# The seams between stages, and the causal corner, in a two-layer streaming encoder step

**Profile.** One profiled execution on the slowest core, in us unless ns is written; L12 is line 12 of the kernel. 1 busy time (PEld: TensorE's weight loads), 2 busy tenths in 40 slices (PEclk: granted clock), 3 DMA queues, 4 the chain that ended last, 5 costly groups with the idle time before them and its releaser, 6 DMA issues. The chain is left out here.

```text
span 3546.5 us, 45943 instructions
## 1 busy us (share of the span) xinstructions
PE 3209.0 (90%) x18420; PEld 2800.8 (79%) x18420; DVE 1239.5 (35%) x2002; ACT 630.9 (18%) x1290; POOL 1071.9 (30%) x525
## 2 busy tenths in 40 slices
PE   7998497588999999997999958997778999999999
PEld 6887375378999999996888847775467999999998
DVE  3000432753332233335505136663344232323323
ACT  3111222121000000002111115553312000000000
POOL 4340111442233332335355300000162332234330
PEclk9999555799999999999999979998989999999999
DMA  4221221421111111111222115326640111111111
GB/s 145 95 87 38 66 72 45 154 77 36 36 36 59 47 35 35 35 48 36 86 96 94 63 39 167 96 78 207 234 145 28 36 48 35 35 45 49 47 35 54
DMA packets 196299, 257.77 MB, mean 73 GB/s; under 512 B 35684, under 2 KB 132968, under 8 KB 196168
## 3 DMA queue, kind: packets, MB, share of 16 engines
q1 hardware_dynamic: 154936, 195.07, 17.5%
q10 hardware_dynamic: 40464, 59.81, 4.9%
q0 software_dynamic: 768, 1.05, 0.1%
HBM read 205.78 MB, written 50.65 MB: 72 GB/s over the span
## 5 line engine op out<-in xcount | busy, mean ns | idle before, releaser
L61 POOL TENSOR_TENSOR A_weights<-A_raw,g_one 128x1024 fp32r<-128x1024 f32 (+1 forms) x95 | 206.6, 2175 | 573.6 <-PE A_bank L951 323.4
L925 PE MATMUL A_bank<-A_xth,A_weights 128*128 128x384 f32 x1056 | 353.7, 335 | 0.0
L925 PE MATMUL B_bank<-B_xth,B_weights 128*128 128x384 f32 x1056 | 353.6, 335 | 0.0
L926 PE MATMUL A_bank<-A_xth,A_weights 128*128 128x384 f32 x1056 | 353.4, 335 | 0.0
L927 PE MATMUL A_bank<-A_xtl,A_weights 128*128 128x384 f32 x1056 | 353.3, 335 | 0.0
L927 PE MATMUL B_bank<-B_xtl,B_weights 128*128 128x384 f32 x1056 | 353.2, 335 | 0.0
L926 PE MATMUL B_bank<-B_xth,B_weights 128*128 128x384 f32 x1056 | 353.2, 334 | 0.0
L61 POOL TENSOR_TENSOR B_weights<-B_raw,g_one 128x1024 fp32r<-128x1024 f32 (+1 forms) x63 | 143.8, 2282 | 589.2 <-PE B_bank L951 323.4
L697 PE MATMUL A_bank<-A_weights,A_xth 128*128 128x512 f32 x720 | 283.4, 394 | 0.3 <-POOL A_weights L644 0.3
L698 PE MATMUL A_bank<-A_weights,A_xth 128*128 128x512 f32 x720 | 281.3, 391 | 0.0
L699 PE MATMUL A_bank<-A_weights,A_xtl 128*128 128x512 f32 x720 | 281.2, 391 | 0.0
(11 more groups left out here) (414 smaller groups left out, 6059.7 us busy)
## 6 DMA issues: line engine op xcount, KB each, us to landing
A_raw<-in_w_gu_dram SPq DMA_DIRECT2D x21, 1024.0 KB, 5.3
B_raw<-in_w_gu_dram SPq DMA_DIRECT2D x21, 1024.0 KB, 7.4
frun_v<-in_cache_v_dram SPq DMA_DIRECT2D x8, 2048.0 KB, 10.3
B_run_k<-in_cache_k_dram SPq DMA_DIRECT2D x7, 2048.0 KB, 9.6
qkvo<-w_in_hidden ACTq DMA_DIRECT2D x54, 256.0 KB, 2.0
w_in_raw<-in_w_in_a_dram SPq DMA_DIRECT2D x24, 512.0 KB, 3.6
A_raw<-in_w_down_dram SPq DMA_DIRECT2D x11, 1024.0 KB, 4.9
B_raw<-in_w_down_dram SPq DMA_DIRECT2D x11, 1024.0 KB
```

The source lines that it names most:

```text
L61: return pool.tensor_tensor(out, in_, ones, ALU.mult)
L925: pe.matmul(out, h[:, f, k], xth[:, k, thirds[j]], start=(k == 0), stop=False)
L926: pe.matmul(out, l[:, f, k], xth[:, k, thirds[j]], start=False, stop=False)
```

**Starting point.**

| | us |
|---|---|
| median of three runs (3557.43 to 3563.28) | 3558.92 |
| the profiled execution's own time | 3547.93 |
| its span in the trace | 3546.5 |
| A3, second column block with its norm, timeline | about 751 to 808 |
| A3, hand-over to the FFN | 808 to 834 |
| A3, last down product and hand-over | 1624 to 1681 |
| prompt attention | 2128 to 2415 |
| B2, second column block and hand-over | 2650 to 2733 |

**Reference program.**

```
for layer in range(2):
    h = rms_norm(x, g_mix[layer])
    y = mlstm_mixer(h) if layer == 0 else fox_mixer(h, k_all, v_all, logf_all)   # each ends in @ w_out
    x = x + y
    x = x + swiglu(rms_norm(x, g_ffn[layer]), w_gu[layer], w_down[layer])
# between the layers: k, v, f = rms_norm(x, g_kv) @ w_kvf; q, g = rms_norm(x, g_mix[1]) @ w_qg
# fox_attend: 16 heads of 64
s = einsum('bqhd,bkhd->bhqk', q, k) * 64 ** -0.5 + cum_q[..., :, None] - cum_k[..., None, :]
s = where(q_pos[:, None] >= arange(n_keys)[None, :], s, -inf)
o = einsum('bhqk,bkhd->bqhd', softmax(s), v)
```

**Modification.** Four edits to the seams, one to the attention.

- `Linear.vector`: in the second column block DVE takes `follow.low(t - 3)` before it waits for tile t's product, no longer after the sum. After the loop ACT and DVE do high and low of tile 6 ahead of root, and of `make`, of tile 8.
- `Ffn.tensor`: tiles 7 and 8 are turned in the second third (j = 1), before k = 0 and k = 5.
- `Ffn.gpsimd`: the first split of down weights also waits for `tile_made` of all nine tiles.
- Norm without gain: the multiply by the reciprocal root is done by ACT (a copy with a scale per row, 128x1024), no longer by DVE. In the last down product ACT does root(t-1), square(t), scale(t-1), high(t-3), and DVE two sums, make(t-1), low(t-3).
- `fox_prompt`: query blocks are taken in the order i = 7 to 0. The corner's matmuls, `halves` and the rounding go. POOL adds the triangle to the 128 columns of `ncum` that are a unit's corner, for each head of each unit (128 sums of 128x128 in place), once the previous unit's shift has read them; DVE's shift waits for it. Inputs are turned at steps 3, 4, 5, 6.

```diff
@@ class Norm
+    def scale(self, act, t):
+        if not 0 <= t < NT or self.gain is not None:
+            return
+        act.wait_ge(self.inverted, t + 1)
+        if t >= self.SLOTS:
+            act.wait_ge(self.transposed, 2 * (t - self.SLOTS) + 2)
+        act.activation(self.tok[:, t % self.SLOTS, :], self.g.x[:, t, :], ACT.Copy, scale=self.rms[:, t:t + 1]).then_inc(self.tile_made, 1)
...
+        if self.gain is None:
+            return
         if t >= self.SLOTS:
             dve.wait_ge(self.transposed, 2 * (t - self.SLOTS) + 2)
-        if self.gain is None:
-            dve.tensor_scalar(tile, x, rms, None, ALU.mult).then_inc(self.tile_made, 1)
-            return
@@ Linear.scalar
+            follow.high(act, NT - 3)
             follow.root(act, NT - 1)
-            for t in range(NT - 3, NT):
+            for t in range(NT - 2, NT):
                 follow.high(act, t)
@@ Linear.vector
+                    if mode == "residual" and par == 1:
+                        follow.low(dve, t - 3)
                     dve.wait_ge(self.psum_ready, (b0 + bl) * NT + t + 1)
...
                         if par == 1:
-                            follow.low(dve, t - 3)
                             follow.make(dve, t - 1)
...
+            follow.low(dve, NT - 3)
             follow.make(dve, NT - 1)
-            for t in range(NT - 3, NT):
+            for t in range(NT - 2, NT):
                 follow.low(dve, t)
@@ Ffn.gpsimd
                 pool.wait_ge(before.psum_ready, 2 * NT)
+                pool.wait_ge(self.xt.tile_made, NT)
@@ Ffn.tensor, hidden
-                    if making and j == 0 and k in (2, 5):
-                        xt.transpose(pe, NT - 2 + k // 3)
+                    if making and j == 1 and k in (0, 5):
+                        xt.transpose(pe, NT - 2 + k // 5)
@@ Ffn.scalar
-                follow.high(act, t - 4)
                 follow.root(act, t - 1)
                 follow.square(act, t, (self.added, (G - 1) * NY + 2 * t + 2))
-            follow.high(act, NT - 4)
+                follow.scale(act, t - 1)
+                follow.high(act, t - 3)
             follow.root(act, NT - 1)
+            follow.scale(act, NT - 1)
@@ Ffn.vector
-                    follow.low(dve, t - 4)
                     follow.make(dve, t - 1)
+                    follow.low(dve, t - 3)
...
-            follow.low(dve, NT - 4)
@@ fox_prompt
-    IN_STEPS = (1, 2, 3, 5)
+    IN_STEPS = (3, 4, 5, 6)
+    ORDER = range(NP - 1, -1, -1)
...
+                pool.affine_select(out=corner[:, :], in_=corner[:, :], compare_op=ALU.is_ge, fill=NEG,
+                                   base=0, pattern=[[-1, P]], channel_multiplier=1).then_inc(made, 1)
+                def mask(j, i):
+                    if i == ORDER[0]:
+                        pool.wait_ge(nc_loaded[j % SLOTS], j // SLOTS * 32 + 32)
+                    for e in range(2):
+                        cols = ncum[:, j % SLOTS, e, i * P:(i + 1) * P]
+                        if i != ORDER[0]:
+                            pool.wait_ge(shifted, 2 * unit_of(j, i) - 1 + e)
+                        pool.tensor_tensor(cols, cols, corner[:, :], ALU.add).then_inc(masked, 1)
...
+                mask(0, ORDER[0])
                 for j in range(PAIRS):
+                    for n in range(NP):
+                        nj, ni = next_unit(j, n)
+                        if nj < PAIRS:
+                            mask(nj, ni)
+                        if n % HALF == HALF - 1:
+                            scale_gate(j, n // HALF)
...
-                    emptied = unit(j, i) - (1 if 0 < i < HALF else 0)
+                    emptied = unit_of(j, i) - (1 if i < HALF - 1 else 0)
...
-                    for h in range(2):
-                        for e in range(2):
-                            es = rows_of(e)
-                            ins = pe.matmul(ps[e][:, base + width - P:base + width], halves_r[es, h, :], corner_r[es, h, :], start=False, stop=(h == 1))
...
-                pe.wait_ge(rounded, 2)
...
+                    dve.wait_ge(masked, 2 * u + e + 1)
                     settle(dve, settled)
```

More of the change, by code:

```diff
@@ L1862, in turns, with unit, unit_of, next_unit @@
         for j in range(PAIRS + 1):
[L1863 to L1867 removed]
+            for n in range(NP if j < PAIRS else 1):
+                if in_at(j, n) is not None:
+                    use(("in", j + 1, in_at(j, n)))
+                if gate_at(j, n):
+                    use(("gate", *gate_at(j, n)))
                 if j < PAIRS:
[L1869 to L1870 removed]
+                    for e, tiles, _ in prob_groups(ORDER[n]):
+                        use(("prob", j, ORDER[n], e, tiles[0]))
         return at
     at = turns()
[L1875 to L1882 removed]
+    def unit(j, n):
+        return j * NP + n
+    def unit_of(j, i):
+        return unit(j, ORDER.index(i))
+    def next_unit(j, n):
+        return (j, ORDER[n + 1]) if n + 1 < NP else (j + 1, ORDER[0])
+    def unit_before(j, n):
+        return (j, ORDER[n - 1]) if n else (j - 1, ORDER[-1])
     def column(i):
@@ new lines, in scale_gate @@
+                def scale_gate(j, r):
+                    b = block_of(r)
+                    pool.wait_ge(inv_done, NQ * j + r + 1)
+                    if r == 0:
+                        pool.wait_ge(sg_loaded[j % SLOTS], j // SLOTS * 16 + 16)
+                    if j:
+                        pool.wait_ge(turned, at["gate", j - 1, r][0])
+                    tiles = slice(b * HALF, (b + 1) * HALF)
+                    pool.tensor_tensor(gp[:, r].rearrange("p t (e d) -> p (t e) d", e=2), sg[:, j % SLOTS, tiles].rearrange("p t (e d) -> p (t e) d", e=2),
+                                       spread(rinv[:, j % SLOTS, tiles].rearrange("p t e -> p (t e)"), B_HD), ALU.mult).then_inc(gate_made, 1)
@@ L2137, in _ @@
-                shift(0, 0, 1)
+                shift(0, ORDER[0], 0)
+                shift(0, ORDER[0], 1)
                 for j in range(PAIRS + 1):
-                    for i in range(NP if j < PAIRS else 1):
-                        nj, ni = next_unit(j, i)
+                    for n in range(NP if j < PAIRS else 1):
+                        nj, ni = next_unit(j, n)
                         if nj < PAIRS:
                             shift(nj, ni, 0)
-                        if in_at(j, i) is not None:
-                            low_in(j + 1, in_at(j, i))
+                        if in_at(j, n) is not None:
+                            low_in(j + 1, in_at(j, n))
```

176 lines of the change are left out of this document (73 added, 103 removed).

**After the run.** Change in run time: -1.7%.

The changed kernel takes 3497.8 us (median of four runs, 3490.6 to 3503.5) against 3558.2 (3553.0 to 3563.3): a ratio of 0.983, 95% interval 0.980 to 0.986. The profiled execution took 3503.4 us against 3547.9, so the two traces differ by 44.5 us and the medians by 60. The forecast sum was 48.8.

The account below looks back on a forecast made before the run. PE, busy 90% of the 3546.5 us span, was taken to bound the kernel. Seams 36.8, second seam 0 and attention 12 sum to 48.8 us, so 3558.9 falls to 3510; range for 8 in 10: 3496 to 3530.

Parts of the forecast that it names:

- The seams: Output projection to FFN, in A3 and B2: shorter period and hand-over gain 18.4 us each, 36.8 in all, bounds 30 to 38.
- The hand-over: End of each projection-to-FFN seam: 26.3 us from PE's last projection product shrinks to 15.9, no wait left, gain 10.4.
- GpSimd's held-back split: Down split in the seams: ends about 6 us later, priced at nothing; 6 us a seam if its cover were gone.
- The seam behind the FFN: A3 FFN to shared projections: period 5.36 us against 5.39, scale taken as 1.04, gain 0, bounds -3 to +8.
- The attention's start: Prompt attention: PE no longer waits for the rounded corner, starting at 2128.2 instead of 2130.98.
- The attention's pairs: Prompt attention: pair falls from 34.6 to 32.8 us, 29.5 of PE work plus 3.3 of waits.
- signs of being wrong: Pairs over 34 us, a clock dip at each head, or the down split coming late to PE.
- 4 corner matmuls ... 0.28 us ... 2.2 a pair: Prompt attention: removing the corner matmuls saves 0.28 us in each of 64 units, 17.9 us of PE, 2.2 a pair.
- The reversed order: Prompt attention, widest block first: waits in wide steps go, but each pair's head has 1.86 us idle.
- The masks: GpSimd's 128 sums in the attention, 0.40 us each, 51 us: hidden; if not, 0.1 to 0.5 us a unit.
- Rival A: Clock falls at the heads of attention pairs, 2.2 us each, 16.4 in all, giving 3526; 15%.
- the main case: The forecast itself for the whole kernel: 3500 to 3519 us, given 62%.

Follow-up runs that it names:

- run 7: Changed kernel without GpSimd's wait for nine normed tiles before the down split: 2.7 us lost in either seam, ratio 0.986 to the kernel before.
- run 8: Changed kernel with tiles 7 and 8 turned in the first third of the first gate product: 2.1 us lost in A3, 2.0 in B2, ratio 0.995.
- run 11: Changed kernel with early down split and early turning of tiles 7 and 8 together: 7.9 us lost in A3, 6.7 in B2.
- run 3: Changed kernel with the corner matmuls back on PE, no GpSimd masks, block order still reversed: ratio 0.993 to the kernel before, pair 35.17 us.
- run 6: Changed kernel with the old prompt attention, so only the new seams: 3498.0 us, ratio 0.987 to the kernel before.
- run 4: Changed kernel with the old block order, blocks masked ahead and set back by GpSimd: ratio 0.986 to the kernel before, pair 34.32 us.
- run 5: Changed kernel with the old block order and two row copies, even blocks masked in one, odd in the other: ratio 0.989, pair 33.49 us.
- run 2: Changed kernel without GpSimd's 128 mask sums, leaving out the causal corner: ratio 0.988 to the kernel before, pair 33.86 us.
- run 9: Run 5 with the next pair's keys and queries loaded earlier and each row's first block masked by itself: 3513.3 us, ratio 0.988.
- run 10: Changed kernel with the low part of tile t-3 back behind VectorE's wait and sum: 10.6 us lost in either seam.
- run 12: Changed kernel with the seam behind the A3 FFN as before: 401.9 us from last down sum to last shared product, against 402.5 before.
- run 1: Changed kernel plus 12 identity transposes filling PE's gap at each pair's head from the second on: ratio 0.986, pair 34.02 us.

**Why the prediction was right, and where it missed.**

**The seams: right, step by step.** Forecast 18.4 us each, measured 19.5 and 19.4 (19.8 and 19.5 from the first turning). The period went from 8.11 to 6.34 us where 6.5 was forecast, 8.8 us in five instead of 8.0. The hand-over, from PE's last product to ScalarE's last third of the first gate product, went from 834.56 - 808.08 = 26.5 us to 15.6 where 26.3 and 15.9 were worked out: 10.9 instead of 10.4. The queue of VectorE was followed correctly: multiplies of 1.28 us in the hand-over, no wait. GpSimd's held-back split cost nothing: in the changed kernel's trace PE has no wait from 797 to 1600 us. Runs 7, 8 and 11 show that no single edit of the hand-over carries it: with the split held back the early turning costs 2.1, with the turning late the early split costs 2.7, without both 7.9. Of the long multiply the Trainium skill (SBUF — State Buffer, section SBUF: two separate sides) says that VectorE and GpSimd hold their shared ports by turns as an exclusive lock; the trace agrees (3.77 and 3.80 us beside the split, 1.28 where it was held back; in the kernel before and in run 7 the multiply ended 1.1 us after GpSimd's instruction, 818.34 to 817.27 and 781.51 to 780.43).

**The seam behind the FFN: right.** Period 5.45 us, forecast 5.36; the scale took 1.14 us where 1.04 was taken. The terms as written down have 0.95 for it and add up to 5.29, not 5.36, so part of the agreement is luck. The gain, forecast as nothing, is under 1 us.

**The attention's start: right** (3.3 us for 2.8). Runs 3 and 6, where PE waits for the rounded corner again, have 65.1 us from the last shared product to the first turning, near the 64.9 before the change; all other runs have 61.8 to 62.4.

**The attention's pairs: wrong, in two terms and by one rival.** Two of the prediction's own signs of being wrong came true: pairs over 34 us, and a clock that dips at the heads. The step that failed is "4 corner matmuls ... 0.28 us ... 2.2 a pair", with "the loop through VectorE shrinks by the same".
- The corner is worth 1.3 us a pair, not 2.2: PE's busy time went from 32.3 to 31.0 (run 4; 30.8 in run 5), the pair from 35.17 to 33.86 (run 3 against run 2). The 0.28 us of the earlier trace rows is a distance between two starts, and only 0.16 of it (1.3 over 8 units) leaves the pair with the corner. That is 0.9 of the 1.2 us by which the pair at full clock exceeds the forecast.
- The reversed order costs 0.6 us a pair at full clock (run 3 against run 6) where the sum had 0.4. The waits came out right in sum, 34.02 - 30.67 = 3.35 us for the 3.3 worked out, with 1.69 at the head; it is PE's work that was 30.7 instead of 29.5. That 29.5 was a sum of pieces; the prediction's other way to it, 34.6 less 2.5 of waits less 2.2, gives 29.9, and the old pair's 32.3 less the corner as measured gives 31.0.
- The masks were forecast free and cost 0.16 us a pair. With the 0.9 and the 0.2 this is, within 0.1, the whole 1.2.
- Rival A was there at a smaller price. In the changed kernel's trace five of the seven windows have the clock below 1.00, and such a pair is 34.6 to 34.8 us for 34.02. At full clock the stage would have been 279.5 (runs 7 and 11), 3.9 us under the old one; the falls gave back 3.6 of them. The 2.2 us of the earlier trace rows was a fall behind 7.33 us of idle time; behind 1.69 the clock came back sooner, as two windows show, of the hand-over before and of a pair's head in the changed kernel (the first has 0.66 over 10 us, the second 0.79 over 8):

```profile
815.00:825.00 10.00, 5.91 (x29) 5.90 (x29) 6.06 (x6) 1.96 (x4) 2.26 (x1) 0.66 0.66 209
```

```profile
2220.00:2228.00 8.00, 6.68 (x43) 4.98 (x45) 5.63 (x14) 5.66 (x11) 2.79 (x5) 0.79 0.91 278
```

Over the whole stage the forecast had 275.4 us, from the first turning (2128.2) to the end of the last gated output (2403.6), and it took 283.8. The six pairs in the middle were 10.0 us over their 32.8 each, 7.3 of it at full clock and 2.7 by the falls; the first pair, 36.0 for 37, and the last with its tail, 35.9 for 36.7, gave 1.8 back.

What makes the clock fall is not settled. These are the heads of two pairs with the same gap of 1.69 us, first of the changed kernel, then of run 7, whose attention is the same code:

```profile
2221.32 0.50 PE L2061 MATMUL fprompt_scores<-fprompt_kh,fprompt_qh 64*128 64x512 f32 x2 [1.69 <-DVE fprompt_mx L2144]
2222.16 0.53 PE L2061 MATMUL fprompt_scores<-fprompt_kh,fprompt_qh 64*128 64x384 f32 x2
2223.26 1.11 PE L2078 MATMUL fprompt_turn<-g_ident,fprompt_gp 128*128 128x128 f32 x4
```

```profile
2194.05 0.51 PE L2060 MATMUL fprompt_scores<-fprompt_kh,fprompt_qh 64*128 64x512 f32 x2 [1.69 <-DVE fprompt_mx L2143]
2194.86 0.34 PE L2060 MATMUL fprompt_scores<-fprompt_kh,fprompt_qh 64*128 64x384 f32 x2
2195.49 0.66 PE L2077 MATMUL fprompt_turn<-g_ident,fprompt_gp 128*128 128x128 f32 x4
```

The first falls to the lower level (0.53 for 0.34, 1.11 for 0.66), the second doesn't. So the gap alone isn't enough. It speaks for the gap that the old order, with no such gap, showed 1.00 from the second pair on in all five traces (before, runs 4, 5, 6 and 9), and that the filled one did too. Of the eight unfilled traces in reversed order five had falls after the first pair (after, runs 2, 3, 10, 12) and three none (7, 8, 11). In the four of them whose first pair was at 0.88 or 0.89 three or four more followed; run 1's first pair was at 0.89 as well, and with the gap filled none followed. One trace is not proof.

**The size: near, and in the medians partly by luck.** The traces gave 44.5 for 48.8, since the attention gave 9 less than forecast, while the seams gave 2 more and stages that were not edited another 2. The medians gave 60: the profiled execution before lies 10.3 us under its median (and under all four timed ones) and the one after 5.6 over its own. So the median of 3497.8 us lies 12 us below the 3510 forecast, outside the main case of 3500 to 3519, and inside the range of 3496 to 3530 by 1.8 us. The edited stages sum to 42.2 us, 1.2% of the kernel, and the other 18 us between the medians are no effect of the change that a trace shows. In the later comparisons the kernel before has medians of 3547.4, 3542.0 and 3534.0 us where the first four executions gave 3558.2, with executions from 3505.7 to 3563.5; there run 6 (the seams alone) has a ratio of 0.987 and run 5 of 0.989.

**What to carry to other kernels.**

Where two engines' queues meet at a hand-over, follow both from one point in time: undoing the held-back split and the later turning cost 6.7 to 7.9 us together, and 2.0 to 2.7 each alone. Price work taken off an engine by its busy time over a whole period with and without it, not by the distance between two starts. And before a few microseconds are read from whole times, find the stage that differs between executions of the same code, and compare without it.

**What the hardware showed beside.**

- The granted clock of identical code differed between executions: 0.58 to 0.75 in the window from 500 to 640 us, ahead of A3's output projection, and A3's output projection started up to 39 us earlier or later with it (PE busy 509.9 or 551.2 us on the same instructions). Whole times moved by about as much, more than the change was worth in the attention.
- GpSimd's sum of 128x128, 0.40 in the forecast, took 0.46 us (median of 128) beside a VectorE that shifts and copies most of the time, and its 16 sums cost a pair only 0.16 us; its second split of 128x2048 took 4.60 us with no multiply beside it (in the changed kernel) and 5.36 beside a multiply, which then took 4.90 for 1.28.
